# Score products on two row halves, issued in alternation, in an encoder layer on eight cores

### What does this kernel compute?

```python
def band_attention(q, k_band, v_band, bias, valid, sink):
    scale = q.shape[-1] ** -0.5
    s = jnp.einsum('bnqhgd,bnshd->bnhgqs', q, k_band).astype(jnp.float32) * scale
    s = jnp.where(valid[None, :, None, None, None, :], s + bias[None, None], NEG_INF)
    ...                      # softmax over s, with sink in the sum for mixer A
    return jnp.einsum('bnhgqs,bnshd->bnqhgd', p.astype(v_band.dtype), v_band)

def hybrid_mixer(h, w_in, b_in, sinks_a, rel_bias_b, g_grp_a, g_grp_b, w_out, b_out):
    proj = h @ w_in + b_in
    qa, ka, va, qb, kb, vb = jnp.split(proj, SPLITS, axis=-1)
    ...   # A: 8 query heads on 2 key heads, own chunk of 64 rows and 2 before it
    ...   # B: 8 heads, own chunk and 8 chunks before it, learned bias by distance
    y = jnp.concatenate([rms_norm(oa, g_grp_a), rms_norm(ob, g_grp_b)], axis=-1)
    return y @ w_out + b_out
```

### What does the change do?

The zero-padded copies of the queries go away, with their buffers and memsets. Two units are now issued together, r = 0 and r = 1, into two score banks: first both table products, then the score products in alternation, r = 0 on partitions 0 to 63 and r = 1 on partitions 64 to 127. A unit of mixer B holds the four heads of one parity, 2i + r, in place of four heads in a row, and the bias table is stored in that order (`HORDER`). The units of mixer A alternate by key head within a key block. The scheduler issues a pair when at most four units are pending.

```diff
-HORDER = [0, 1, 2, 3, 4, 5, 6, 7]
+HORDER = [0, 2, 4, 6, 1, 3, 5, 7]
...
-    QPX = sb("QPX", [128, 1024], BF16)
+    MASK = sb("MASK", [128, 512], BF16)
...
-        for v in (R2b[:, 18512:21584], QPX[:]):
-            S.op('pool', (lambda e, v=v: e.memset(v, 0.0)), writes=[("qap", 0), ("qap", 1), ("qbp", 0), ("qbp", 1)],
-                 regions=("R2",))
...
-            lst = [("A", kv, ko) for kv in range(2) for ko in koA] + [("B", quad, ko) for ko in koB for quad in range(2)]
+            lst = [("A", r, ko) for ko in koA for r in range(2)] + [("B", r, ko) for ko in koB for r in range(2)]
...
+        def head(kind, a, i):
+            return 4 * a + i if kind == "A" else 8 + 2 * i + a
+
+        def s_pair(u):
...
+            sb_ = [SBANKS[(u + r) % 3] for r in range(2)]
+
+            def fn(e):
+                for r in range(2):
+                    tab = EA[:, ko + 1, r * 4:(r + 1) * 4, :] if kind == "A" else EB[:, tyB[ko], r * 4:(r + 1) * 4, :]
+                    e.matmul(PS[sb_[r]][:], lhsT=IDENTB[:], rhs=tab.rearrange("p h q -> p (h q)"), start=True, stop=False)
+                if kind == "A":
+                    for r in range(2):
+                        rows = slice(r * 64, r * 64 + 64)
+                        ins = e.matmul(PS[sb_[r]][:].rearrange("p (g q) -> p g q", q=128), lhsT=ka[rows, :],
+                                       rhs=QAT[rows, :, tl], start=False, stop=True)
+                else:
+                    for j in range(4):
+                        for r in range(2):
+                            rows = slice(r * 64, r * 64 + 64)
+                            ins = e.matmul(PS[sb_[r]][:, j * 128:(j + 1) * 128], lhsT=kb(j)[rows, :],
+                                           rhs=QBT[rows, j, tl], start=False, stop=(j == 3))
+                return ins
+            S.op('pe', fn, reads=rd + [("ea",), ("eb",), ("identb",)], writes=banks, regions=("R2",), cost=0.7)
+            for r in range(2):
+                pi = (u + r) % NPT
+                S.op('act', (lambda e, r=r, pi=pi: e.activation(out=PT[pi], in_=PS[sb_[r]][:], func=AF.Exp, scale=0.125)),
+                     reads=[banks[r]], writes=[("pt", pi)], regions=("R1hi",))
...
-            if x == n // 2 and m + 1 < TPH and m != 3:
-                pads(m + 1)
...
-            if u < NU and len(pend) < NPT and not blocked:
+            if u < NU and len(pend) <= NPT - 2 and not blocked:
                 def su():
-                    s_unit(u)
-                    pend.append(u)
+                    s_pair(u)
+                    pend.extend((u, u + 1))
```

More of the change, by code:

```diff
@@ L258, in build_nc @@
     PT = [R1b[:, 11264 + i * 512:11264 + (i + 1) * 512] for i in range(NPT)]
-    QAP = [R2b[:, 18512 + i * 1024:18512 + (i + 1) * 1024].rearrange("p (a g q) -> p a g q", a=2, g=4) for i in range(2)]
-    QBP = [v.rearrange("p (h q) -> p h q", q=128) for v in (R2b[:, 20560:21584], QPX[:])]
     S = Sched()
@@ L415, in setup @@
              reads=[("sink",)], writes=[("exps",)])
-    MASK = QPX[:, 0:512]
     def load_tables():
-        for i, (dst, src, key) in enumerate(((MASK, maskB_d, ("qbp", 1)),
+        for i, (dst, src, key) in enumerate(((MASK[:], maskB_d, ("mask",)),
                                              (EB[:].rearrange("p a h q -> p (a h q)"), rbT_d, ("eb",)),
@@ L428, in table_op @@
             in1=MASK[:, ty * 128:(ty + 1) * 128].unsqueeze(1).broadcast_to([128, 8, 128]),
-            op0=ALU.mult, op1=ALU.add), reads=[("qbp", 1), ("eb",)], writes=[("eb",)])
+            op0=ALU.mult, op1=ALU.add), reads=[("mask",), ("eb",)], writes=[("eb",)])
     def ada_mm(lhs, keys, i, hh):
@@ L838, in kv_src @@
             return ka, kb, VAP[:, pk, :], VBP[:, pk, :], [[("kvp", i)] for i in range(4)]
[L840 to L849, removed]
         def s_deps(u):
@@ L853, in s_deps @@
             kk = kv_src(m, ko)[4]
-            return kk[0 if kind == "A" else 1] + [("qap" if kind == "A" else "qbp", m % 2)], [ps_key(SBANKS[u % 3])]
+            qk = [("QAT" if kind == "A" else "QBT", g, m // 4) for g in range(4)]
+            return kk[0 if kind == "A" else 1] + qk, [ps_key(SBANKS[(u + r) % 3]) for r in range(2)]
         def pv_deps(u):
@@ L858, in pv_deps @@
             kk = kv_src(m, ko)[4]
-            h0 = (8 if kind == "B" else 0) + 4 * a
-            return kk[2 if kind == "A" else 3] + [("pt", u % NPT)], [ps_key(2 + i // 7) for i in (h0, h0 + 3)]
-        def s_unit(u):
+            hs = [head(kind, a, i) for i in (0, 3)]
+            return kk[2 if kind == "A" else 3] + [("pt", u % NPT)], [ps_key(2 + i // 7) for i in hs]
+        def head(kind, a, i):
+            return 4 * a + i if kind == "A" else 8 + 2 * i + a
+        def s_pair(u):
             m, kind, a, ko, x, n = units[u]
@@ L864, in s_unit @@
             ka, kb, va, vb, kk = kv_src(m, ko)
[L865 to L886, removed]
@@ L887, in s_unit @@
-            S.op('pe', fn, reads=rd, writes=[ps_key(sb_)], regions=("R2",), cost=0.45)
-            S.op('act', lambda e: e.activation(out=PT[pi], in_=PS[sb_][:], func=AF.Exp, scale=0.125),
-                 reads=[ps_key(sb_)], writes=[("pt", pi)], regions=("R1hi",))
-            if x == n // 2 and m + 1 < TPH and m != 3:
-                pads(m + 1)
+            tl = slice(m * 128, (m + 1) * 128)
+            rd, banks = s_deps(u)
+            sb_ = [SBANKS[(u + r) % 3] for r in range(2)]
[15 more added lines that the diff above has]
+                return ins
@@ L904, in pv_unit @@
             pi = u % NPT
-            slots = [oslot((8 if kind == "B" else 0) + 4 * a + i, m) for i in range(4)]
+            slots = [oslot(head(kind, a, i), m) for i in range(4)]
             def fn(e):
@@ L910, in fn @@
                     bk, c, st_ = slots[i]
-                    rhs = va[:, a * 65:(a + 1) * 65] if kind == "A" else vb[:, (4 * a + i) * 65:(4 * a + i + 1) * 65]
+                    rhs = va[:, a * 65:(a + 1) * 65] if kind == "A" else vb[:, (2 * i + a) * 65:(2 * i + a + 1) * 65]
                     ins = e.matmul(PS[bk][:, c:c + 65], lhsT=PT[pi][:, i * 128:(i + 1) * 128], rhs=rhs, start=st_,
@@ L1083, in mixer @@
             first.setdefault(un[0], x)
-        pads(0)
-        pads4 = False
         ngu = 3 * NFIRST
@@ L1095, in mixer @@
                 save_kv()
-            if not pads4 and not early and u >= first[3]:
-                pads4 = True
-                pads(4)
             if u >= NU and not pend and not late[0]:
@@ L1141, in mixer @@
             if go[1] == 2:
-                u += 1
+                u += 2
         lst = source(u)
```

### Where does the old version spend its time?

One profiled execution on the slowest core, in us unless ns is written; L12 is line 12 of the kernel. 1 busy time (PEld: TensorE's weight loads), 2 busy tenths in 40 slices (PEclk: granted clock), 3 DMA queues, 4 the chain that ended last, 5 costly groups with the idle time before them and its releaser, 6 DMA issues.

```text
span 1393.0 us, 21268 instructions; the slowest of 8 cores (1380.8 to 1393.0 us)
## 1 busy us (share of the span) xinstructions
PE 1291.6 (93%) x7661; PEld 631.1 (45%) x7661; DVE 469.6 (34%) x870; ACT 446.0 (32%) x876; POOL 186.6 (13%) x374
## 2 busy tenths in 40 slices
PE   2598999999899999999999999999988899999997
PEld 1244444554445544444444444444544454444443
DVE  2321112453554445221443111243244444522122
ACT  2521111333555553211332111233465555321110
POOL 3000101122111112000321001012011011200000
PEclk9999999999999999999999999999999999999999
DMA  9998957749125338995457564302521332899111
GB/s 174 201 172 146 167 94 120 131 76 167 16 36 119 67 61 134 168 163 141 140 164 167 110 132 82 72 1 46 96 42 31 62 65 58 144 172 168 44 48 60
DMA packets 32094, 148.21 MB, mean 106 GB/s; under 512 B 3274, under 2 KB 8567, under 8 KB 20344
## 3 DMA queue, kind: packets, MB, share of 16 engines
q0 software_dynamic: 26128, 129.64, 52.3%
q1 hardware_dynamic: 5864, 17.22, 3.6%
HBM read 258.36 MB, written 8.40 MB: 192 GB/s over the span
## 4 chain that ended last, share of the span: by engine, by line
PE 84%; DMA 6%; DVE 4%; issue 3%; ACT 2%; POOL 1%; another core or an unknown queue 0%; DVEq 0%; ACTq 0%; POOLq 0%
PE psall L660 20%; PE psall L619 16%; PE psall L622 16%; PE psall L774 9%; PE psall L695 6%; PE psall L984 4%; DMA X<-x 3%; PE psall L709 2%; PE psall L882 2%; PE psall L912 1%; PE psall L877 1%; DMA R<-w_ada 1%; PE psall L650 1%; DMA RING<-w_gu 1%; PE psall L525 1%
## 5 line engine op out<-in xcount | busy, mean ns | idle before, releaser
L660 PE MATMUL psall<-R 128*128 128x512 bf16 x1320 | 288.6, 379 | 0.0
L619 PE MATMUL psall<-HT,RING 128*128 128x512 bf16 x928 | 222.1, 383 | 4.9 <-DMA RING<-w_gu 4.9
L629 DVE TENSOR_TENSOR R<-SG,psall 128x512 bf16<-128x512 f32 x136 | 93.5, 688 | 375.3 <-ACT SG L627 354.3
L622 PE MATMUL psall<-HT,RING 128*128 128x512 bf16 x928 | 219.2, 379 | 0.0
L627 ACT ACTIVATE SG<-psall 128x512 f32<-128x512 f32 x136 | 81.2, 597 | 381.4 <-PE psall L622 381.4
L660 PEld LDWEIGHTS psall<-R 128*128 128x128 bf16 x1320 | 128.3, 98 | 151.3
L774 PE MATMUL psall<-HT,RING 128*128 128x512 bf16 x640 | 147.2, 382 | 4.2 <-ACT HT L510 1.6
L619 PEld LDWEIGHTS psall<-HT,RING 128*128 128x128 bf16 x928 | 90.9, 99 | 114.1 <-issue 8.3
L622 PEld LDWEIGHTS psall<-HT,RING 128*128 128x128 bf16 x928 | 90.9, 98 | 109.8 <-issue 0.5
L569 DVE TENSOR_TENSOR XH<-psall,GG 128x1024 f32<-128x1024 f32 x48 | 58.7, 1223 | 205.5 <-ACT SG L561 188.9
L561 ACT ACTIVATE SG<-psall 128x1024 bf16<-128x1024 f32 x48 | 49.2, 1024 | 237.7 <-PE psall L660 189.1
(11 more groups left out here) (136 smaller groups left out, 1113.7 us busy)
## 6 DMA issues: line engine op xcount, KB each, us to landing
RING<-w_gu POOLq DMA_DIRECT2D x53, 1024.0 KB, 9.3
R<-w_down POOLq DMA_DIRECT2D x44, 512.0 KB, 15.4
R<-w_ada POOLq DMA_DIRECT2D x10, 1024.0 KB, 21.0
RING<-w_in POOLq DMA_DIRECT2D x10, 1024.0 KB, 9.7
RING<-w_ada POOLq DMA_DIRECT2D x8, 1024.0 KB, 9.3
out<-X SPq DMA_DIRECT2D x16, 512.0 KB, 2.7
R<-w_gu POOLq DMA_DIRECT2D x5, 1024.0 KB, 57.0
X<-x POOLq DMA_DIRECT2D x8, 512.0 KB, 28.0
```

The lines of the kernel that those rows point to most:

```text
L619: e.matmul(PS[bG][:], lhsT=rb[:, k, jj * 128:(jj + 1) * 128], rhs=HT[:, k, tb * 512:(tb + 1) * 512], start=(k == 0), stop=(k == 7))
L622: ins = e.matmul(PS[bU][:], lhsT=rb[:, k, 256 + jj * 128:256 + (jj + 1) * 128], rhs=HT[:, k, tb * 512:(tb + 1) * 512], start=(k == 0), sto ...
L629: S.op('dve', (lambda e, bU=bU, sgi=sgi, j=j, tb=tb: e.tensor_tensor(out=AT[:, tb, j, :], in0=SG[:, sgi, :], in1=PS[bU][:], op=ALU.mult)), ...
L660: ins = e.matmul(PS[bk][:], lhsT=AT[:, t // 4, j, (t % 4) * 128:(t % 4 + 1) * 128], rhs=WD[:, j, hh * 512:(hh + 1) * 512], start=(j == 0), ...
```

### How long did it take before?

| quantity | value |
|---|---|
| time, median of 3 runs (lowest to highest) | 1392.88 us (1392.02 to 1393.11) |
| profiled execution: its own time | 1394.55 us |
| profiled execution: span of the slowest core | 1393.0 us |
| spans of the eight cores | 1380.8 to 1393.0 us |
| granted TensorE clock, mean of a core | 0.990 to 0.994 |
| TensorE products (PE) busy | 1291.6 us, 93%, 7661 products |
| TensorE weight loads (PEld) busy | 631.1 us, 45% |
| VectorE (DVE) busy | 469.6 us, 34% |
| ScalarE (ACT) busy | 446.0 us, 32% |
| GpSimd (POOL) busy | 186.6 us, 13% |
| chain that ended last, share on PE | 84% |

### What did the forecast say?

TensorE, 93% busy, was taken to bound the kernel; 18 us saved on products, less 2 to 4 us for waits and 3 to 4 us for row changes, gave about 1381 us, 8 times in 10 between 1370 and 1398.

### Did it help?

The kernel needs nearly the same time, 0.28% less.

The kernel became a little faster: 1389.6 us (median of 20 runs, 1387.17 to 1392.33) beside 1393.05 us before in the same series. The ratio is 0.9972, with a 95% interval of 0.9965 to 0.9978; that is 3.9 us (the plain medians lie 3.5 us apart), and the forecast was 12.

What follows compares the result with a forecast made beforehand.

Steps and rivals of the forecast that it cites:

- 18 us of product time saved: Score products of mixers A and B: 70 B pairs save 0.17 us each, 31 A pairs 0.21 us each.
- The bound: TensorE, 93% busy over the whole span, limits the kernel, so its time saved on scores should shorten the whole.
- The overlap: Score products on different row halves run side by side, saving 0.21 us per A pair and 0.17 per B pair.
- a bound of 32 ns for each load and product: Mixer B's eight small score products: about 32 ns each, so 0.26 us per pair counted instead of 0.21.
- the charge for changes between 128 and 64 rows: TensorE, between table and score products: changes of row form may cost another 3 to 4 us in all.
- an emptying of the array at each change: Rival on TensorE: two 0.17 us tails per pair, 34 us, giving about 1409 us; slower by over 0.2%: 0.25.
- The charge of 2 to 4 us for waits on the exponential: Score banks: a pair needs two of three at once, so waits for the exponential may grow; 2 to 4 us.
- The slack of VectorE and GpSimd: The copies and memsets that go away lie on these engines, which have slack; no saving was counted for them.

### Why was the prediction wrong in its size?

The forecast was a gain of 12 us: 18 us of product time saved, less 2 to 4 us for longer waits on the exponential and 3 to 4 us for changes between products over 128 rows and over 64. The direction came true, with a third of the size.

The main cause: TensorE pays about 0.1 us each time it goes from products over 128 rows to products over 64 rows, or back, and each pair of units does both, 0.198 us, while running the two halves side by side saves 0.213 to 0.219 us. Over the 31 pairs of mixer A and the 70 of mixer B that is 20 us paid against 22 us saved. With the score products run over all 128 rows (called full rows below), so that neither happens, and everything else as changed, the kernel stood at 0.9983 of before (0.9973 to 0.9992), beside 0.9972 (0.9965 to 0.9978) for the whole change: the row halves are worth about 1.5 us, with an uncertainty of 1.6.

- The bound was right: TensorE at 93% sets the time, and work added to it comes through. Two more changes of form in each pair of mixer B, 15 us on TensorE, made the kernel 11 us slower; taking the overlap away, 22 us on TensorE, made it 14 us slower. So roughly two thirds to three quarters of TensorE's time reach the end, where the forecast took all of it.
- The overlap was right, and a little better than forecast. I took 18 us, with a bound of 32 ns for each load and product; partners started 3 to 4 ns apart and pairs followed each other in steps of 56 to 66 ns, which saves 22 us. That this came true is in line with the Trainium skill, page "TensorE: Matmul & The Clock Gate", Part 3, which gives starts about 4 ns apart for products on different rows of the array.
- The step that failed is the charge for changes between 128 and 64 rows. The forecast put them at 3 to 4 us in all; they cost 20 us on TensorE. I had named an emptying of the array at each change as the strongest way to a loss, priced at 34 us from the 0.17 us by which a product outlasts its step. A stop at each change is what came, of 0.1 us, so it ate the gain and did not turn it into a loss; whether the array empties in it was not shown. Nothing in the trace before showed a change between 128 and 64 rows, and I put the price near zero, with no row for it, where the row in hand allowed up to 34 us.
- The charge of 2 to 4 us for waits on the exponential was too small as a wait and not needed in the sum. These waits grew from 7.4 to 19.7 us on the slowest cores; that a pair takes two of the three score banks is the likely reason, but no run varied the banks. Full rows in the same order have 20.2 us of them and are no slower than before, so about as much was made up elsewhere; where was not traced. These waits are not where the gain of the halves went.
- The slack of VectorE and GpSimd was read rightly: with the padded copies and memsets made again the kernel took 1389.55 us, the same.

Of the measured 3.9 us some 1.5 us thus belong to the row halves, and 2.4 us (1.1 to 3.8) to the rest of the change, the order in pairs by parity, which full rows keep. How the order gives them is only partly settled. On the mean of the eight cores, in the executions taken side by side, the kernel before stood at 1386.8 us and full rows at 1386.4, hardly a difference; the slowest core stood at 1392.6 and 1389.9. The cores lie closer together in the new order. In the profile before, the first mixer stage, from its first projection to the next gate/up product, took 247 to 254 us on the eight cores, and after the change 249 to 252. What makes it vary less was not tried.

The granted clock is an open end. In the fast executions its mean over all cores was 0.9917 before and 0.9917 with full rows, but 0.9903 with row halves; at 1390 us that is about 2 us, an estimate that holds if TensorE works through all the time at the lower clock. In the profiled executions the clock stood at 1.2 GHz instead of 2.4 for 9.8 us of the two mixer stages before, 6.8 us with full rows and 13.7 us after the change (means of the eight cores); on the slowest core after the change one such stretch, from 405.2 to 412.0 us, came behind a wait of 2.56 us. The row halves may thus have lost part of their gain to the clock as well; no run separated this.

### What carries over to other kernels?

Products on disjoint halves of the rows run side by side, but count the changes between whole and half rows and price each at about 0.1 us here: with two changes in each run of eight products of 128 columns the gain was nearly gone. By these numbers a longer run of half-row work between two changes should keep more of it; that was not tried. Before forecasting a new form of instruction, look whether any row before shows it next to the old one; if none does, the range must span the price from nothing to the full tail of the pipeline. And judge a saving on the bounding engine by the whole stretch from one piece of neighbouring work to the next, not by the instructions that went away.

### What did the runs show that was not expected?

- Alternation was hardly needed. With four products of one half issued in front of four of the other, the second half still started 13 ns after the first, a pair of mixer B took 868 ns in place of 858, and the kernel was 1.7 us slower, with an uncertainty of 1.6. The Trainium skill, page "TensorE: Matmul & The Clock Gate", Part 3, says of products "strict FIFO, no reordering"; this trace does not agree across the halves: a product seems to have waited only for those of its own half, since products of one half were measured 56 to 66 ns apart. The records do not name the half, so this is inferred from the steps.
- No weight load ran ahead across a change of row form: the first load of the new form started 4 ns before its product, at 397.79 us, after 0.42 us without a load. Whether the 0.1 us is the load that could not run ahead or an emptying of the array was not separated.
- The time of the slowest of eight cores moved more than their mean: 2.7 us against 0.4 us between the kernel before and the one with full rows.
